# Order of the halo projections, and squares of x on GpSimd, in a fused attention and pooling layer

**Trace summary.** One profiled execution on the slowest core, in us unless ns is written; L12 is line 12 of the kernel. 1 busy time (PEld: TensorE's weight loads), 2 busy tenths in 40 slices (PEclk: granted clock), 3 DMA queues, 4 the chain that ended last, 5 costly groups with the idle time before them and its releaser, 6 DMA issues.

```text
span 1457.8 us, 24107 instructions; the slowest of 8 cores (1452.6 to 1457.8 us)
## 1 busy us (share of the span) xinstructions
PE 1419.0 (97%) x7966; PEld 736.2 (51%) x7966; DVE 724.1 (50%) x1197; ACT 518.2 (36%) x954; POOL 94.4 (6%) x182
## 2 busy tenths in 40 slices
PE   5899999999999999999999999999999999999999
PEld 3447644455555555555555555544444444444444
DVE  4426755755666766675666766675222222111221
ACT  4146644644444444544544445421111111111000
POOL 0100000001000000000000000010000000000000
PEclk9899999999999999999999999999999999999999
DMA  9981447867456465647456465554555555555894
GB/s 193 209 238 38 147 136 173 157 117 120 69 88 109 70 102 78 111 61 123 72 98 94 70 106 78 82 88 75 100 84 87 82 80 85 87 79 81 181 229 134
DMA packets 103186, 160.78 MB, mean 110 GB/s; under 512 B 53456, under 2 KB 71888, under 8 KB 102992
## 3 DMA queue, kind: packets, MB, share of 16 engines
q0 software_dynamic: 25488, 92.81, 42.2%
q1 hardware_dynamic: 65904, 57.86, 15.9%
q10 hardware_dynamic: 11664, 8.46, 1.9%
HBM read 223.98 MB, written 16.12 MB: 165 GB/s over the span
## 4 chain that ended last, share of the span: by engine, by line
PE 93%; DMA 3%; DVE 2%; issue 1%; ACT 1%; SPq 0%; ACTq 0%; DVEq 0%; POOL 0%; POOLq 0%
PE ps L936 87%; PE ps L819 2%; PE ps L834 2%; PE ps L853 1%; DMA s_xs<-xc 1%; DMA s_wf<-wf 1%; DMA s_cxt<-xc 0%; DMA s_cw<-wst 0%; DVE s_acc L1228 0%; ACT s_csq L1041 0%; PE ps L802 0%; ACT s_crr L1053 0%; SPq L1916 0%; PE ps L863 0%; PE ps L875 0%
## 5 line engine op out<-in xcount | busy, mean ns | idle before, releaser
L936 PE MATMUL ps<-s_chO,s_wf 128*128 128x480 bf16 (+1 forms) x3072 | 648.8, 363 | 1.9 <-DVE s_ckst L1358 1.7
L936 PEld LDWEIGHTS ps<-s_chO,s_wf 128*128 128x128 bf16 x3072 | 295.6, 98 | 288.8 <-issue 4.7
L936 PE MATMUL ps<-s_chO,s_cw 128*128 128x480 bf16 (+1 forms) x1024 | 216.5, 363 | 0.0
L1528 DVE SCALAR_TENSOR_TENSOR s_ctg<-s_ctg,ps 128x480 f32<-128x480 f32 (+1 forms) x64 | 41.4, 646 | 237.8 <-PE ps L936 236.1
L1053 ACT ACTIVATE s_crr<-ps 128x480 f32<-128x480 f32 (+4 forms) x152 | 81.5, 536 | 190.7 <-PE ps L819 177.8
L936 PEld LDWEIGHTS ps<-s_chO,s_cw 128*128 128x128 bf16 x1024 | 98.6, 98 | 96.0 <-issue 0.9
L1173 ACT ACTIVATE s_ctg<-ps,s_halfb 128x480 f32<-128x480 f32 x64 | 41.8, 654 | 258.6 <-PE ps L936 258.6
L1634 POOL DMA_DIRECT2D s_wf<-wst x120 | 63.4, 528 | 1001.7 <-PE ps L936 970.9
L936 PE MATMUL ps<-s_chT,s_cw 128*128 128x256 bf16 (+1 forms) x640 | 109.3, 326 | 0.0
L1041 ACT ACTIVATE s_csq<-ps 128x480 bf16<-128x480 f32 (+4 forms) x152 | 81.3, 535 | 43.0 <-PE ps L936 36.9
L1122 ACT ACTIVATE s_cE<-ps 128x472 bf16<-128x472 f32 (+1 forms) x96 | 53.5, 558 | 108.3 <-PE ps L834 88.4
(11 more groups left out here) (125 smaller groups left out, 1383.0 us busy)
## 6 DMA issues: line engine op xcount, KB each, us to landing
s_wf<-wst POOLq DMA_DIRECT2D x120, 512.0 KB, 6.2
s_cw<-wst POOLq DMA_DIRECT2D x50, 512.0 KB, 6.2
s_xs<-xc SPq DMA_DIRECT2D x24, 512.0 KB, 9.8
s_cxt<-xc SPq DMA_DIRECT2D x16, 256.0 KB, 8.2
s_ck<-k2d SPq DMA_DIRECT2D x8, 512.0 KB, 7.8
s_xs<-xc SPq DMA_DIRECT2D x8, 480.0 KB, 7.5
s_cxr<-xc SPq DMA_DIRECT2D x16, 240.0 KB, 5.3
out<-s_cob SPq DMA_DIRECT2D x16, 240.0 KB, 5.0
```

What stands on the lines that cost most here:

```text
L936: ins = t.matmul(ps[p.bank][:, 0:n], lhsT=lhs, rhs=rhs, start=kc == 0, stop=kc == steps - 1)
L1528: v.scalar_tensor_tensor(out=tg[p.g], in0=tg[p.g], scalar=1.0, in1=ps[p.bank][:, 0:n], op0=ALU.add, op1=ALU.mult).then_inc(s.bank[p.bank], 1)
```

**Timings so far.**

| | us |
|---|---|
| median of 3 runs | 1486.73 |
| lowest, highest | 1462.11, 1626.24 |
| the profiled execution | 1459.42 |
| span of its slowest core (core 6, kind c) | 1457.8 |

**Reference program.**

```python
h = rms_norm(x, norm_gain)
proj = jnp.einsum('bsd,de->bse', h, w_in)                 # (B, S, IN_COLS)
q, k, v, z_attn, u_pool, z_pool, gates = jnp.split(proj, splits, axis=-1)
q = rms_norm(q.reshape(shp), q_norm_gain)
k = rms_norm(k.reshape(shp), k_norm_gain)
for g, (window, dilation) in enumerate(((128, 1), (512, 4), (2048, 16))):
    ...  # partial rope, o_g, lse_g = dilated_window_attention(qg, kg, v[:, :, g], window, dilation)
y_attn = jnp.einsum('bsc,cd->bsd', attn * jax.nn.silu(z_attn), w_branch_attn)
...  # pooling branch: y_pool
merged = g_attn * y_attn + g_pool * y_pool
x = x + jnp.einsum('bsd,de->bse', merged, w_out)
```

**Patch.** From the third halo chunk on, the pieces go head by head, the value and then the key, where before all 8 values of a chunk came ahead of its 8 keys. The squares of x of the third chunk to the last but one (in kinds b and c) are made on GpSimd as a product of x with itself, with a semaphore of their own; ScalarE keeps the first two chunks and the last. On GpSimd they stand in its list ahead of the seventeenth weight load, and each waits for its block of x and for its half buffer.

```diff
--- before.py
+++ after.py
@@ -392,9 +392,11 @@
         v = [weight(("b", BV + 16 + h)) for h in range(NHEAD)]
         k = [weight(("b", BK + 16 + h)) for h in range(NHEAD)]
 
-        for what, c in [("v", 0), ("v", 1), ("k", 0), ("k", 1)] + [(what, c) for c in range(2, kd.nh) for what in "vk"]:
-            for h in range(NHEAD):
-                out.append((what, h, 2, c, 0, kd.size[c], (v if what == "v" else k)[h]))
+        runs = [(what, c, h) for what in "vk" for c in range(2) for h in range(NHEAD)]
+
+        runs += [(what, c, h) for c in range(2, kd.nh) for h in range(NHEAD) for what in "vk"]
+        for what, c, h in runs:
+            out.append((what, h, 2, c, 0, kd.size[c], (v if what == "v" else k)[h]))
     for h in range(NHEAD):
         units = []
         for g in range(3):
@@ -691,9 +693,11 @@
                 uses[self.xpos(c, j)] += 16
                 self.xval[(c, j)] = uses[self.xpos(c, j)]
 
-        self.sqx0, self.acc0 = [0], [0]
+        self.sqx0, self.sqg0, self.acc0 = [0], [0], [0]
         for c in range(self.chunks):
-            self.sqx0.append(self.sqx0[-1] + (16 if self.wide(c) else 8))
+            n = 16 if self.wide(c) else 8
+            self.sqx0.append(self.sqx0[-1] + (0 if self.by_pool(c) else n))
+            self.sqg0.append(self.sqg0[-1] + (n if self.by_pool(c) else 0))
             self.acc0.append(self.acc0[-1] + (15 if self.wide(c) else 8))
         self.trios = () if kd.nh else (7, 14)
 
@@ -717,6 +721,10 @@
         self.tensor = {(w, u): [q for q in at(w) if 3 * self.pieces[q].i + self.pieces[q].g == u]
                        for w in "KVQ" for u in range(24)}
 
+    def by_pool(self, c):
+
+        return self.kd.nh > 0 and 2 <= c < self.chunks - 1
+
     def wide(self, c):
 
         return self.kd.nh > 0 and c > 0 and 2 * self.kd.size[c] > W0
@@ -756,7 +764,7 @@
         self.ones, self.con, self.clr, self.vz = sem("ones_set"), sem("consts_made"), sem("pads_cleared"), sem("vst_cleared")
 
         self.ga, self.gd = sem("gain_act"), sem("gain_dve")
-        self.sqx, self.acc, self.stat = sem("x_squared"), sem("x_summed"), sem("x_sum_spread")
+        self.sqx, self.sqg, self.acc, self.stat = sem("x_squared"), sem("x_squared_by_gpsimd"), sem("x_summed"), sem("x_sum_spread")
         self.rsl, self.rs, self.sc, self.late, self.halo = (
             sem("rms_log"), sem("rms_made"), sem("x_scaled"), sem("late_copied"), sem("pool_halo_set"))
 
@@ -1202,7 +1210,8 @@
         if q in P.qk_at:
             exps(P.qk_at[q])
         for c, j in P.sq_at.get(q, ()):
-            square_x(c, j)
+            if not P.by_pool(c):
+                square_x(c, j)
         if 3 <= q < P.ns1 + 3:
             spill(q - 3)
 
@@ -1215,6 +1224,12 @@
     nclr = npl = nes = 0
     rope_no = 0
 
+    def squared(c, i):
+        if P.by_pool(c):
+            v.wait_ge(s.sqg, P.sqg0[c] + i + 1)
+        else:
+            v.wait_ge(s.sqx, P.sqx0[c] + i + 1)
+
     def add_x(c, j):
 
         if P.wide(c):
@@ -1222,7 +1237,7 @@
             for kc in (2 * j, 2 * j + 1):
                 if kc:
                     no = P.acc0[c] + kc
-                    v.wait_ge(s.sqx, P.sqx0[c] + kc + 1)
+                    squared(c, kc)
                     if kc > 1:
                         v.wait_ge(s.acc, no - 1)
                     v.tensor_tensor(out=M.acc[:, 0:m], in0=M.acc[:, 0:m], in1=M.sqf[0][:, W0 * (kc % 2):W0 * (kc % 2) + m],
@@ -1231,7 +1246,7 @@
         m2 = 2 * kd.pitch[c]
         no = K.add_no(c, j)
         ts = K.square_tiles(c)
-        v.wait_ge(s.sqx, P.sqx0[c] + j + 1)
+        squared(c, j)
         if no > 1:
             v.wait_ge(s.acc, no - 1)
         v.tensor_tensor(out=M.acc[:, 0:m2], in0=M.acc[:, 0:m2], in1=ts[(j - 1) % len(ts)][:, 0:m2],
@@ -1608,9 +1623,37 @@
     if NH and kd.hl < 128:
         for k in range(kd.nvst):
             g.memset(M.vst[k][:], 0.0).then_inc(s.vz, 1)
+    def square_x(c, j):
+
+        m = kd.pitch[c]
+        xv = M.xs[P.xpos(c, j)][:, 0:2 * m]
+        g.wait_ge(s.x[P.xpos(c, j)], P.xval[(c, j)])
+        if P.wide(c):
+            for kc in (2 * j, 2 * j + 1):
+                dst = M.sqf[0][:, W0 * (kc % 2):W0 * (kc % 2) + m]
+                if kc == 0:
+                    g.wait_ge(s.stat, c)
+                    dst = M.acc[:, 0:m]
+                elif kc > 2:
+                    g.wait_ge(s.acc, P.acc0[c] + kc - 2)
+                xk = xv[:, m * (kc % 2):m * (kc % 2) + m]
+                g.tensor_tensor(out=dst, in0=xk, in1=xk, op=ALU.mult).then_inc(s.sqg, 1)
+        elif j == 0:
+            g.wait_ge(s.stat, c)
+            g.tensor_tensor(out=M.acc[:, 0:2 * m], in0=xv, in1=xv, op=ALU.mult).then_inc(s.sqg, 1)
+        else:
+            ts = K.square_tiles(c)
+            if j > len(ts):
+                g.wait_ge(s.acc, K.add_no(c, j - len(ts)))
+            g.tensor_tensor(out=ts[(j - 1) % len(ts)][:, 0:2 * m], in0=xv, in1=xv, op=ALU.mult).then_inc(s.sqg, 1)
+
     for k, key in enumerate(P.worder):
         if k < FIRST:
             continue
+        if NH and k == P.first16:
+            for c in range(2, P.chunks - 1):
+                for j in range(8):
+                    square_x(c, j)
         sl = P.wslot(k)
         if not NH and k == 7:
             for x, lo, hi in K.pads[0:K.nclr0]:
```

**Predicted.** TensorE, busy 97% of the span, and unchanged core 0 (1452.9 us) limit any gain; core 1's 11 us loss less 5 us hidden gives +6 us, 1457.4 to 1463 us, or 1467 us by the lowest time of 1462.11 us; range 1453 to 1490 us.

**Outcome.** New time over old: 1.0128, so slower.

| | before | after |
|---|---|---|
| median us (lowest to highest) | 1474.96 of 4 runs (1462.11 to 1626.24) | 1480.63 of 4 runs (1472.33 to 1488.82) |
| profiled execution | 1459.42 | 1474.28 |
| span of core 0 / core 1 / core 6 in it | 1452.9 / 1457.4 / 1457.8 | 1451.7 / 1472.7 / 1464.5 |

The ratio of after to before is 1.0128, 95% interval [1.0084, 1.0172]: within 2%, but longer beyond the noise. In part of the executions of every kernel here, before and after alike, several cores have a lower granted clock and the time is 10 us or more longer; two of the four times of after (1486.98 and 1488.82 us) are such ones and raise the ratio. The other two, 1472.33 and 1474.28 us, stand 0.7% above the two lowest of before, 1462.11 and 1463.19 us.

A forecast was written before the change was run, and what follows sets the result against it.

The forecast's parts named there:

- the cause given for it: Core 1's wide chunks: a GpSimd square of 128x512 takes an estimated 1.2 to 1.4 us, against 622 ns on ScalarE.
- the slower engine's pace: Squares feed adds through two half buffers: 16 links of 1.3 us, 21 us a chunk, against 12.6 us on core 1.
- half of the loss would be hidden: Core 1: fifth chunk some 8 us longer, fourth perhaps 3 us; earlier start and ScalarE's relief take 5 us off, leaving +6 us.
- the place where it hurts: Core 1's fourth and fifth chunks: VectorE waits in order, and TensorE waits at the sum of the chunk.
- core 6 would stay near 1458 us: Core 6's longer pieces were to hide the GpSimd squares, so its span would stay near 1458 us.
- The feared case: Core 6's three wide chunks: 2 us squares need 32 us each, some 20 us covered; end near 1495 us; slower had chance 0.13.
- the waits of the key-norm matmuls for ScalarE: Core 6, 112 to 250 us: 5.8 us of waits; without them and a few us of other gaps, end near 1452 us.
- gained more than 5 us: Whole kernel: cores 0 and 4 run unchanged code, core 0 taking 1452.9 us, so the gain cannot exceed about 5 us.

**Why the prediction was wrong.**

The prediction said: no real change, 1467 us, with core 1 up by 6 us and core 6 unmoved. Measured was a ratio of 1.0128 [1.0084, 1.0172], within 2% but longer beyond the noise, with core 1 up by 15.3 us in the profiled executions (1457.4 to 1472.7 us) and core 6 by 6.7 us. That core 1 would lose came out right largely by luck: the cause given for it, that a GpSimd square takes longer than a ScalarE one, is worth 1.9 us of the 13.0 us lost there (the loss that is left when the two engines do not disturb each other).

**The main cause.** SBUF is the on-chip memory that holds the engines' operands, PSUM the one that takes TensorE's results. While GpSimd multiplies x with itself and VectorE adds two operands from SBUF, whichever of the two starts second is held back: VectorE's 128x512 add goes from 0.69 us to 1.37 us, or the square from 1.03 us to 1.55 us. With GpSimd's squares and the running sum moved to PSUM, so that VectorE's add reads only one operand from SBUF, the add was back at 699 ns and core 1 at 1459.4 us: of the 13.0 us lost between the matmuls that sum the squares of the third chunk and of the fifth, 11.2 us were gone, with all squares still on GpSimd. With GpSimd making products that nobody reads, and ScalarE making the real squares, the adds took 1211 ns and core 1 lost 10.6 us to the kernel with the new order alone (1467.0 against 1456.4 us). With memsets of about the same busy time in their place, which read nothing, it lost nothing (1456.5 us).

The Trainium skill, "SBUF — State Buffer", section "Who interferes with whom", says that a VectorE instruction with two SBUF inputs contends with a GpSimd instruction that reads SBUF, and not with one that only writes it. The three runs agree: 1211 ns beside products, 691 ns beside memsets, 699 ns with one operand in PSUM.

**Failed step: VectorE's adds were taken as given.** The prediction let a chunk of 16 blocks (a square and an add each) go at the slower engine's pace, and put that at 1.2 to 1.4 us a block, the length of a GpSimd square estimated from one bf16 copy. That the squares would lengthen the adds, and the adds the squares, stood at nothing in it. Undisturbed, GpSimd is faster than was thought: with the sum in PSUM its squares follow each other without a pause every 1.03 us. In the changed kernel a block takes 1.62 us, so 0.6 us of it are the sharing. There neither engine sets the pace by its own length: with two half buffers a square waits for the add two blocks earlier, and a pair of blocks takes a held square, a held add and two signals, 1.55 + 1.37 + 0.32 = 3.24 us. The two errors nearly cancel: 21 us were forecast for the adds of the fifth chunk, and they stretch over 22.9 us (153.57 to 176.46 us, against 14.1 us before). The size of this term came out by luck.

**Failed step: half of the loss would be hidden by an earlier start and by ScalarE's relief.** The prediction put 8 us in the fifth chunk and 3 us in the fourth, and took 5 of these 11 us off. Measured were 9.3 and 3.7 us, 13.0 us in all, with nothing taken off. GpSimd did start early, but only three squares fit ahead of the first add, since the rest wait for a half buffer. ScalarE was relieved of its squares, but its copies of values stood idle for 30.4 us (between 90 and 250 us) behind key scalings: a relieved engine gained nothing behind a VectorE that sits in its adds.

**Held: the place where it hurts.** VectorE, in order, keeps key scalings behind the slow adds, ScalarE waits for them, and TensorE stops at the sum of the chunk, 4.39 us in the fourth and 9.79 us in the fifth chunk of core 1. The length of the last stop is no measure of the loss: with the squares alone it was 4.03 us at the same loss, with the sum in PSUM 6.68 us at a loss of 1.9 us.

**Failed: core 6 would stay near 1458 us.** It took 1464.5 us. Its pieces of 512 columns do not hide the squares: its adds and squares are slowed in the same way (927 and 1284 ns). With the new order alone core 6 took 1452.2 us, so the squares cost it 12.3 us and the order gave back 5.6 us. The feared case, squares of 2 us and 1495 us, did not come: core 6's squares in the two half buffers took 1284 ns in the mean.

**Right, and of no use: the order.** Alone it takes the cores with five halo chunks to between 1451 and 1455 us; core 6 comes to 1452.2 us, as forecast for it without the waits of the key-norm matmuls for ScalarE, although only half of the 5.8 us of these waits went (those of 512 columns, 2.9 us to 0). Cores 1 and 5 stay at 1456.4 and 1458.0 us and set the end, so nothing can be seen in the total (1459.60 us at its best, 1459.35 us the kernel before). No run here gained more than 5 us either, as forecast.

Not settled: how the 12.3 us of core 6 are made up, as the sum was not moved to PSUM there; and what part of core 1's loss is TensorE's clock. Between the sums of the fourth and the fifth chunk its granted clock was 0.81 after and 0.99 before, and its busy time 28.85 us and 26.89 us, so up to 2 us of the 9.3 us may be slower matmuls.

**What to carry to other kernels.**

Before work is moved to GpSimd, look at what VectorE does in the same stretch: if it reads two operands from SBUF while GpSimd reads SBUF, price a product and an add as nearly one behind the other (here 1.39 to 1.45 us for the two), not as two that overlap. Keeping VectorE's running sum in PSUM, or giving GpSimd work that only writes, took the price away. In a chain through two buffers, price a block by the slower engine's own pace and also by half the round trip of producer, consumer and signals, and take the larger: with the sum in PSUM it was GpSimd's pace (1.03 us), in the changed kernel the round trip (3.24 us for two).

**What the runs showed of the hardware.**

- A GpSimd product of 128x512 f32 with itself takes 1.03 to 1.04 us undisturbed, 1.5 times VectorE's add of that size (0.69 us). The Trainium skill, "GPSIMD Engine Reference", section "4.1 Engine selection", puts two-input operations at about twice VectorE's time; at this size the trace shows 1.5.
- When both run without a pause, a product takes 1.45 us (13 in 18.84 us) and an add 1.39 us (4 in 5.55 us), about one of each in that time, against 1.04 + 0.69 = 1.73 us one behind the other: nearly, but not wholly, in turn. The Trainium skill, "SBUF — State Buffer", section "Who interferes with whom", calls this contention an exclusive lock and says that the issue order decides who blocks. The trace agrees on the order (the second to start is the longer one); that a held pair takes some 0.3 us less than the sum shows that the two are not wholly apart.
- In the run with the sum in PSUM, VectorE's scalings of 128x300, which read two operands from SBUF, still took up to 1.30 us beside squares (0.52 us before), while its adds with one operand in PSUM took 0.70 us beside them.
- TensorE's granted clock fell in the stops that this made: on core 1 it was 1.00 between 150 and 160 us, with TensorE busy for 9.63 of the 10 us, then 0.76 between 160 and 170 us (busy 4.09 us), 0.50 (1.2 GHz) between 170 and 180 us (busy 1.63 us), and 1.00 again from 190 us.
